# State-space heads: C used raw, one state product per pair of heads, its decay applied afterwards

**Profiler page.** How to read it: one execution, slowest core, us unless ns; L and a number is a source line. 1 busy time by engine, 2 the same in 40 slices (tenths; PEclk the granted TensorE clock), 3 DMA queues, 4 the chain that set the end, 5 groups by cost and what they waited for, 6 DMA issues and landing times.

```text
span 3713.3 us, 54469 instructions
## 1 busy us (share of the span) xinstructions
PE 3336.4 (90%) x21318; PEld 3148.5 (85%) x21318; DVE 1435.5 (39%) x2140; ACT 1026.1 (28%) x1411; POOL 337.6 (9%) x255
## 2 busy tenths in 40 slices
PE   7984779799989999999899965697999899999997
PEld 6973449698989999999889955696989899999996
DVE  1565544614442212212603446856244522122126
ACT  2122442523241111111413325434232411111112
POOL 1674101000200000000100020010001000000001
PEclk9987999999999999999999988899999999999998
DMA  4673751226111111111122114322261111111112
GB/s 133 197 247 111 231 178 58 83 76 233 40 34 50 47 45 45 46 45 43 39 87 68 51 48 167 118 79 79 80 239 40 34 45 46 45 49 48 45 38 59
DMA packets 366743, 319.90 MB, mean 86 GB/s; under 512 B 19680, under 2 KB 308881, under 8 KB 366211
## 3 DMA queue, kind: packets, MB, share of 16 engines
q1 hardware_dynamic: 346527, 295.66, 25.5%
q10 hardware_dynamic: 19940, 21.96, 1.8%
q0 software_dynamic: 144, 0.52, 0.0%
HBM read 287.69 MB, written 30.74 MB: 86 GB/s over the span
## 4 chain that ended last, share of the span: by engine, by line
PE 79%; DVE 9%; issue 4%; DMA 3%; ACT 3%; POOL 1%; SPq 1%; DVEq 0%; ACTq 0%; POOLq 0%
PE ps L329 66%; PE ps L1696 2%; POOL kpage L1111 1%; PE ps L344 1%; PE ps L1432 1%; DVE spl_w L314 1%; PE ps L988 1%; PE ps L1674 1%; PE ps L716 1%; PE ps L1058 1%; PE ps L1038 1%; DMA vpage<-in_cache_fox_v 1%; DVE prob L1003 1%; ACT x L1491 1%; DVE x L1477 1%
## 5 line engine op out<-in xcount | busy, mean ns | idle before, releaser
L329 PE MATMUL ps<-xs,spl_w 128*128 128x344 f32 x12456 | 1987.2, 322 | 28.2 <-DVE xs L500 11.6
L329 PEld LDWEIGHTS ps<-xs,spl_w 128*128 128x128 f32 x12456 | 1981.7, 190 | 30.6 <-issue 19.2
L314 DVE TENSOR_TENSOR spl_w<-raw_w,spl_w 128x1024 fp32r<-128x1024 f32 x268 | 334.8, 1249 | 755.1 <-ACT spl_w L310 751.2
L329 PE MATMUL ps<-hs,spl_w 128*128 128x344 f32 x3168 | 500.6, 320 | 0.0
L329 PEld LDWEIGHTS ps<-hs,spl_w 128*128 128x128 f32 x3168 | 499.8, 188 | 0.0
L310 ACT CAST spl_w<-raw_w 128x1024 fp32r<-128x1024 f32 x268 | 279.4, 1043 | 352.1 <-PE ps L329 333.5
L1912 DVE TENSOR_TENSOR sum_x<-sq,ps 128x1032 f32<-128x1032 f32 x44 | 54.1, 1229 | 351.4 <-PE ps L329 351.4
L1896 ACT CAST hs<-sum_x 128x1032 f32 (+1 forms) x44 | 46.5, 1056 | 472.1 <-DVE sum_x L1912 472.1
L1111 POOL TENSOR_TENSOR kpage<-kpage,qb 128x1024 f32<-128x1024 f32 x64 | 154.8, 2443 | 97.4 <-DMA kpage<-in_cache_fox_k 97.3
L1416 POOL MEMSET sum_x<- 128x1032 f32 x6 | 5.8, 961 | 1731.5 <-DVE hs L1914 1438.2
L1382 DVE SCALAR_TENSOR_TENSOR x<-x,ps 128x1032 f32 (+1 forms) x48 | 58.9, 1228 | 264.4 <-PE ps L329 264.4
(11 more groups left out here) (385 smaller groups left out, 2865.3 us busy)
## 6 DMA issues: line engine op xcount, KB each, us to landing
kpage<-in_cache_fox_k SPq DMA_DIRECT2D x128, 256.0 KB, 3.4
vpage<-in_cache_fox_v SPq DMA_DIRECT2D x128, 256.0 KB, 3.0
raw_w<-in_w_gate SPq DMA_DIRECT2D x44, 512.0 KB, 3.8
raw_w<-in_w_up SPq DMA_DIRECT2D x44, 512.0 KB, 3.8
mkv<-in_cache_mem_k SPq DMA_DIRECT2D x16, 1024.0 KB, 8.5
raw_w<-in_w_down SPq DMA_DIRECT2D x32, 512.0 KB, 3.8
raw_w<-in_w_in_cd SPq DMA_DIRECT2D x28, 512.0 KB, 3.8
spill_d<-acc ACTq DMA_DIRECT2D x16, 516.0 KB, 2.7
```

Of the source, the lines that this page charges most:

```text
L314: dve.tensor_tensor(spl_w[:, s, 1], raw_w[:, s], spl_w[:, s, 0].bitcast(F32), ALU.subtract).then_inc(lo_ready, 1)
L329: mm = pe.matmul(ps[:, 3 * s + t, 0:width], spl_w[:, s, a, k], part[:, k, width * t:width * (t + 1)], start=(k == 0 and step == 0), stop=( ...
```

**Old kernel.**

| what | before |
|---|---|
| time, median of 3 runs | 3720.2 us (3716.58 to 3721.86) |
| the profiled execution: its time, its span | 3715.0 us, 3713.3 us |
| TensorE, VectorE, ScalarE, GpSimd busy, share of the span | 90%, 39%, 28%, 9% |
| 2155 to 2215 us (preparation, states): TensorE, VectorE, ScalarE, GpSimd busy | 42.05, 34.20, 9.22, 19.86 us of 60 |
| 2215 to 2291 us (heads): the same | 38.27, 58.02, 52.10, 0.00 us of 76 |
| granted TensorE clock, in the two stretches | 0.91, 0.75 |
| DMA: share of the time and GB/s, in the two stretches | 0.10 and 31, 0.32 and 112 |

**Reference program.**

```python
def _ssd(xdt, da, bm, cm, h0):
    ...
    acs = jnp.cumsum(ac, axis=2)
    causal = jnp.tril(jnp.ones((lc, lc), bool))[None, None, :, :, None, None]
    seg = jnp.exp(jnp.where(causal, acs[:, :, :, None] - acs[:, :, None, :], -jnp.inf))
    cb = jnp.einsum('bctgn,bcsgn->bctsg', cc, bc)
    y_diag = jnp.einsum('bctsg,bctsgr,bcsgrp->bctgrp', cb, seg, xc)
    decay_to_end = jnp.exp(acs[:, :, -1:] - acs)
    chunk_states = jnp.einsum('bclgn,bclgr,bclgrp->bcgrpn', bc, decay_to_end, xc)
    chunk_decay = jnp.exp(acs[:, :, -1])
    ...
    y_off = jnp.einsum('bclgn,bcgrpn,bclgr->bclgrp', cc, h_prev, jnp.exp(acs))
    y = (y_diag + y_off).reshape(b, nc * lc, nh, hp)[:, :l]
    return y, h_last.reshape(b, nh, hp, ns)
```

**Change tried.** The product with the state takes C as it is, for both heads of a pair at once (128 columns of the state instead of two times 64), into PSUM banks of its own. VectorE scales that product by `exp(acs)` of the pair (`past`), where the decay rows of the two heads lie on 64 partitions each, adds skip term and inner product (`within`), and then the scaled part (`y`); the first block has no state before it. The rows for the drops have four buffers, in other memory than before, and are loaded beside the decay rows: pair `c + 1`'s rows are issued ahead of pair `c`'s decay rows. ScalarE makes both drops of even pairs and one of odd pairs; VectorE makes the other. ScalarE's copy of the last state moves behind pair 0's exponentials and goes to `hprev`. `bc_row` and `ctail` move under the last part of `hprev`, and the wait for their stores moves from `xdt` to the state of block 6. The removed helpers and heads stand above, and are cut here to "...".

```diff
--- before
+++ after
@@ -225,6 +225,7 @@
         hprev = sb("hprev", [P, NT, SI], F32, xs_area)
         xs_area.close()
         xs_area = ExitStack()
+        under_rows = sb("under_rows", [P, 14, SI], F32, xs_area)
         bc_row = sb("bc_row", [DECB, 2 * SG * SN], F32, xs_area)
         ctail = sb("ctail", [CONVW - 1 + DECB, CCH], F32, xs_area)
         xs_area.close()
@@ -2190,7 +2191,6 @@
                 dve.wait_ge(sem("cb_products"), q + 1)
                 dve.tensor_tensor(cbT[:, g, i0:i0 + 4], ps[:, 6 + q % 2, :].rearrange("p (i n) -> p i n", n=P),
                                   causal[:].unsqueeze(1).to_broadcast([P, 4, P]), ALU.mult).then_inc(sem("cb_ready"), 1)
-            dve.wait_ge(sem("cd_rows_stored"), 1)
             for i in range(NT):
                 dve.wait_ge(sem("xT_nat"), i + 1)
                 b = 2 * (i % 2)
@@ -2225,6 +2225,8 @@
             dve.wait_ge(sem("dec_ready"), 2)
             for i in range(NT):
                 h = hprev[:, i].rearrange("p (h d) -> p h d", h=SH)
+                if i == NT - 2:
+                    dve.wait_ge(sem("cd_rows_stored"), 1)
                 if i:
                     dve.wait_ge(sem("state_ready"), i)
                     then(dve.tensor_tensor(h, hprev[:, i - 1].rearrange("p (h d) -> p h d", h=SH),
@@ -2258,130 +2260,180 @@
         def act_states(act):
             act.wait_ge(pe_steps, step("lastT_ready"))
             act.wait_ge(sem("state_products"), NT)
-            act.copy(work[:, 1], ps[:, 4:6, :].rearrange("p a n -> p (a n)")).then_inc(act_steps, mark("last_ready"))
+            act.copy(hprev[:, NT - 1], ps[:, 4:6, :].rearrange("p a n -> p (a n)")).then_inc(act_steps, mark("last_ready"))
             act.wait_ge(act_steps, step("last_ready"))
             act.dma_start(O["ssm_state_prompt"][0, 0].rearrange("(c r) p n -> (r p) c n", r=2),
-                          work[:, 1].rearrange("p (c n) -> p c n", c=DC)).then_inc(sem("last_stored"), 16)
+                          hprev[:, NT - 1].rearrange("p (c n) -> p c n", c=DC)).then_inc(sem("last_stored"), 16)
+
+        def in_two(ap):
+            return ap.rearrange("p (a n) -> p a n", a=2)
+
+        def upper(t):
+            return t[:, :, DC // 2:DC].rearrange("p a k n -> p a (k n)")
+
+        m_buf = [in_two(head_too[:, 0]), upper(beside_halves), in_two(acc[:, 0, 0:SEQ]), in_two(acc[:, 1, 0:SEQ])]
+        row_buf = [upper(raw_w), in_two(head_too[:, 1]), in_two(work[:, 0]), in_two(work[:, 1])]
+        decay_buf = [xbc[:, 8, 0:SEQ], xbc[:, 9, 0:SEQ]]
+
+        def block_of(ap, i):
+            return ap[:, i // 4, P * (i % 4):P * (i % 4 + 1)]
+
+        def diag_ps(c):
+            return ps[:, 4 * (c % 2):4 * (c % 2) + 2, :]
+
+        def past_ps(c):
+            return ps[:, 4 * (c % 2) + 2:4 * (c % 2) + 4, :]
+
+        def seg_exp(h):
+            return 3 * (h // 2) + h % 2 + 1
+
+        def decay_exp(c):
+            return 3 * c + 3
+
+        def later_tokens(ap):
+            return ap.rearrange("p a n -> p (a n)")[:, P:SEQ]

         def sp_heads(sp):
...
+            g = G0["cd_out_d"]
+            sp.wait_ge(hi_ready, 2 * g + 1)
+            sp.wait_ge(lo_ready, 2 * g + 1)
+            sp.wait_ge(tile_done, 2 * g)
+
+            def rows(c):
+                if c == 1:
+                    sp.wait_ge(sem("state_products"), NT)
+                for h in (2 * c, 2 * c + 1):
+                    if c >= 2:
+                        sp.wait_ge(sem("head_exp"), seg_exp(h - 4))
+                    sp.dma_start(row_buf[h % 4], in_two(acs_d[h:h + 1, :].to_broadcast([P, SEQ]))).then_inc(page_loaded[h % 4], 16)
+
+            def decays(c):
+                if c == 0:
+                    sp.wait_ge(sem("xT_nat"), NT)
+                    sp.wait_ge(sem("cb_ready"), 4)
+                if c >= 2:
+                    sp.wait_ge(sem("y_ready"), c - 1)
+                for r in range(2):
+                    sp.dma_start(decay_buf[c % 2][SD * r:SD * (r + 1)],
+                                 acs_d[2 * c + r:2 * c + r + 1, :].to_broadcast([SD, SEQ])).then_inc(sem(f"row_loaded{c % 2}"), 16)
+
+            rows(0)
+            decays(0)
+            rows(1)
+            decays(1)
+            rows(2)
+            for c in range(2, SH // 2):
+                if c + 1 < SH // 2:
+                    rows(c + 1)
+                decays(c)
+
+        def on_scalar(h):
+            return h % 2 == 1 or h // 2 % 2 == 0
+
+        def act_drop(act, h):
+            act.wait_ge(page_loaded[h % 4], 32 * N_STEP // 2 + 16 * (h // 4 + 1))
+            if h == 1:
+                act.wait_ge(lo_ready, 2 * G0["cd_out_d"] + 1)
+            if h >= 4:
+                act.wait_ge(sem("head_products"), h // 2 - 1)
+            elif h >= 2:
+                act.wait_ge(sem("state_products"), NT)
+            for i in range(NT):
+                ins = act.activation(block_of(m_buf[h % 4], i), block_of(row_buf[h % 4], i), ACT.Relu, bias=acs_n[:, i, h:h + 1], scale=-1.0)
+            chain(act, "act")(ins)
+
+        def act_seg(act, h):
+            if not on_scalar(h):
+                act.wait_ge(sem("head_diff"), h // 4 + 1)
+            act.activation(m_buf[h % 4], m_buf[h % 4], ACT.Exp, scale=-1.0 if on_scalar(h) else 1.0).then_inc(sem("head_exp"), 1)
+
+        def act_decay(act, c):
+            act.wait_ge(sem(f"row_loaded{c % 2}"), 16 * (FH // 2 + 2 * (c // 2) + 2))
+            act.activation(decay_buf[c % 2], decay_buf[c % 2], ACT.Exp).then_inc(sem("head_exp"), 1)

         def act_heads(act):
...
+            for c in range(SH // 2):
+                for h in (2 * c, 2 * c + 1):
+                    if on_scalar(h):
+                        act_drop(act, h)
+                        if h % 2 == 1 and not on_scalar(h - 1):
+                            act_seg(act, h - 1)
+                        act_seg(act, h)
+                act_decay(act, c)
+                if c == 0:
+                    act_states(act)
+
+        def dve_heads(dve):
+            def diff(h):
+                dve.wait_ge(page_loaded[h % 4], 32 * N_STEP // 2 + 16 * (h // 4 + 1))
                 if h >= 4:
...
+                    dve.wait_ge(sem("head_products"), h // 2 - 1)
                 for i in range(NT):
...
+                    ins = dve.tensor_scalar(block_of(m_buf[h % 4], i), block_of(row_buf[h % 4], i), acs_n[:, i, h:h + 1], 0.0,
                                             ALU.subtract, ALU.min)
                 ins.then_inc(sem("head_diff"), 1)

...
             def masked_in(h):
...
+                dve.wait_ge(sem("head_exp"), seg_exp(h))
+                m = m_buf[h % 4].rearrange("p a (i n) -> p a i n", n=P)
+                dve.tensor_tensor(m, m, cbT[:, h // (SH // SG)].rearrange("p (a i) n -> p a i n", a=2), ALU.mult).then_inc(sem("m_ready"), 1)
+
+            def past(c):
+                dve.wait_ge(sem("past_products"), c + 1)
+                dve.wait_ge(sem("head_exp"), decay_exp(c))
+                e = decay_buf[c % 2][:, P:SEQ]
+                dve.tensor_tensor(e, e, later_tokens(past_ps(c)), ALU.mult).then_inc(sem("y_part"), 1)
+
+            def within(c):
+                dve.wait_ge(sem("head_products"), c + 1)
+                dve.scalar_tensor_tensor(out=xbc[:, c, 0:SEQ], in0=xbc[:, c, 0:SEQ], scalar=dskip[:, c:c + 1],
+                                         in1=diag_ps(c).rearrange("p a n -> p (a n)"), op0=ALU.mult, op1=ALU.add).then_inc(sem("y_part"), 1)

             def y(c):
...
+                dve.wait_ge(sem("y_part"), 2 * c + 2)
+                dve.tensor_tensor(xbc[:, c, P:SEQ], xbc[:, c, P:SEQ], decay_buf[c % 2][:, P:SEQ], ALU.add).then_inc(sem("y_ready"), 1)
+
             for c in range(SH // 2):
...
                 masked_in(2 * c)
...
+                if c + 1 < SH // 2 and not on_scalar(2 * c + 2):
+                    if c == 0:
+                        dve.wait_ge(sem("state_products"), NT)
                     diff(2 * c + 2)
+                if c:
+                    within(c - 1)
                 masked_in(2 * c + 1)
                 if c:
                     y(c - 1)
+                past(c)
+            within(SH // 2 - 1)
             y(SH // 2 - 1)

         def pe_heads(pe):
+            def past(c):
+                if c == 1:
+                    pe.wait_ge(act_steps, step("last_ready"))
+                if c >= 2:
+                    pe.wait_ge(sem("y_ready"), c - 1)
+                for i in range(1, NT):
+                    mm = pe.matmul(block_of(past_ps(c), i), hprev[:, i - 1, P * c:P * (c + 1)],
+                                   xbc[:, 10 + 2 * c // (SH // SG), P * i:P * (i + 1)], start=True, stop=True)
+                mm.then_inc(sem("past_products"), 1)
+
+            past(0)
             for c in range(SH // 2):
...
                 pe.wait_ge(sem("m_ready"), 2 * c + 2)
...
                 for i in range(NT):
...
+                    for r in range(2):
+                        h = 2 * c + r
```

(45 more changed lines are left out.)

**After the run.** New time over old: 0.9927, so faster.

The changed kernel takes 3691.59 us (median of 4 runs, 3689.59 to 3693.87), against 3718.4 us (3716.58 to 3721.86) for the kernel before in the same series: 26.8 us less, a ratio of 0.9927 with a 95% interval of 0.991 to 0.9944. The profiled execution has a span of 3690.1 us, against 3713.3 us.

A forecast was written before the change was run, and what follows sets the result against it. VectorE and ScalarE, waiting for rows, bound the heads: last state copied near 2210, 46.4 us for seven pairs, 7 for waits, 3 to 4 for the last mask and product; gv load near 2267, 24 us earlier. Expected 3697 us, within 3685 to 3710.

The forecast's parts named there:

- everything behind the heads starts with the `gv` load: End of the heads: the last head product releases this load, which was to start near 2267 us, 24 us earlier.
- `xdt` without the wait would come 7 us sooner: Ahead of the heads: xdt could start near 2173 us instead of 2180.14, ending the states some 7 us earlier.
- a loss of a microsecond or two: TensorE clock: a lower clock might give back a microsecond or two of the earlier gv load.
- pair 0's loads, drops and exponentials would run under the sum of the states: Start of the heads: pair 0's row work overlaps the state sums; before, first rows landed only at 2224.41 us.
- 46.4 us for seven pairs: ScalarE in the heads: seven pairs, at 8.0 us for an even pair and 5.6 for an odd one.
- 7 us of waits on decay rows: ScalarE in the heads: 7 us added to the seven pairs' work for decay rows that are issued late.
- forecast at 6.7 us a pair: VectorE in the heads: 6.7 us a pair on average where it had 7.8.
- The step that fell short: Decay rows in the heads: issued late, after the addition two pairs back, as reason for 7 us of waits.
- the growth of the transfers from 1 to 1.5 MB a pair: Row loads in the heads: transfers grow from 1 to 1.5 MB a pair; no time was given for it.
- The strongest way to the other side: Decay-row loop in the heads: once per pair, 12 us each, giving 3728 us; slower by over 0.2% had chance 0.03.

**Why the prediction was right, and where it was not.**

The main cause of the 26.8 us: two thirds are won ahead of the work per pair. With the wait of `xdt` for the stores and the late start of the head rows both put back, the kernel took 3711.1 us, 8.8 us under the kernel before; 18.0 us hang on these two parts, 8.8 us on the new work per pair. Each of the two parts put back alone costs 10.5 us (3703.6 and 3703.7 us). The medians of the kernel before differ by up to 3 us between the series; by the start of the `gv` load in the profiles the two parts are worth 21.5 of 28.3 us.

The forecast was 3697 us, 3685 to 3710; it is 3691.6 us. The step "everything behind the heads starts with the `gv` load" held: that load starts 28.3 us sooner, counted from ScalarE's last copy of `gv` ahead of the heads, where the forecast had 24. The distance from it to the end grew by only 0.8 us.

- The forecast said that `xdt` without the wait would come 7 us sooner. It came 7.6 us sooner, and the last state was copied 9.7 us sooner. The other 2.1 us are transposes: while `xdt` waited, TensorE stood still and the granted clock fell to 0.53 from 2177 to 2187 us, where one group of eight transposes took 1.97 us; in the changed kernel it is 1.00 and such a group takes 1.09 us. With the wait for the stores put back alone the clock fell to 0.54 and the last state came 9.5 us later again. The forecast had the clock as a loss of a microsecond or two; here it was a gain.
- The forecast said that pair 0's loads, drops and exponentials would run under the sum of the states. They did: ScalarE ended pair 0 at 2204.1 us, 6.5 us ahead of the copy of the last state. With the late start put back, pair 1's first drop began 13.8 us after that copy, and not 1.0. The forecast read 2224.41 us as the landing of the first rows in the kernel before; that is head 1's row. Head 0's row had landed by 2215.38 us, when VectorE began its drop. The sum does not use this reading.
- The forecast gave ScalarE 46.4 us for seven pairs and 7 us of waits on decay rows. From pair 1's first drop to the last decay exponential it was 53.2 us, of which 8.0 us were such waits. The 7 us were not worked out from rows, so that they came near is partly luck. VectorE, forecast at 6.7 us a pair, had room: it was busy for 45.9 of the 55 us from 2212 to 2267.
- The step that fell short is the reason given for those waits: that decay rows are issued late, after the addition two pairs back. The chain of waits of the changed kernel shows just that (an addition ends at 2227.77 us, decay rows are issued at 2227.79 us), but it is not the whole limit. With a third buffer, which lifts that condition, the kernel took 3690.7 us and ScalarE still waited 6.0 us for decay rows. With these also issued first it took 3692.0 us and no decay exponential waited, but the drops waited 6.5 us for their rows instead; 4.5 us of this was for one row, issued 3.8 us later than in the changed kernel and 4.2 us longer under way. The forecast named the growth of the transfers from 1 to 1.5 MB a pair and gave it no price. The rows do take longer: the DMA engines were busy for 0.60 of the time from 2212 to 2267 us, against 0.33 in the heads before, and the median time from issue to landing of a head's row went from 3.5 to 5.4 us. How the 8.0 us divide between late issue and slow landing no run shows.
- The strongest way to the other side was a loop from decay rows over exponential, scaling and addition back to decay rows, once per pair, 12 us each. The loop is on the chain of waits of the changed kernel, but with two buffers it goes round once for two pairs, in 16.6 us (decay rows issued at 2227.79 and at 2244.42 us), 8.3 us a pair. With the decay rows issued ahead of the next pair's rows, and nothing else changed, the kernel took 3703.9 us: the next pair's rows, and not the decay rows alone, then wait for the addition, and the round takes 19.2 us. So the order of issue is worth 13.7 us by the medians and 9.9 us by the start of the `gv` load, no less than the 8.8 and 6.8 us that are left for the new work per pair, of which this order is a part.

The Trainium skill says in "DMA: Bandwidth & Descriptors", section "Issuing engines are not separate DMA queues", that DMAs started by different engines run on the same 16 DMA engines and interleave there. The trace agrees: ScalarE's store of the last state took 7.2 us beside SyncE's rows, and 3.2 us with the late start of the rows put back.

What stays open: whether ScalarE or VectorE would set the pace of the pairs if the rows took no time, since no run took the transfers away; and what raw C, the one product per pair and the four row buffers are each worth, since only the order of issue was undone by itself.

**What to carry to other kernels.**

Work that stands behind a store only because two tensors share memory, and work that needs no result of the stage before it, are the cheap gains beside a chain of small stages: undo them one by one and all together, and the rest is what the new arithmetic is worth. Where loads of several kinds go through one queue in program order, put those whose condition comes first ahead; a load whose buffer is freed late holds up all that stand behind it. A further buffer won nothing here, where the transfers took longer as soon as they were issued earlier: look at the time from issue to landing before and after, not only at the time of issue.

**What was not expected of the hardware.**

A stop of TensorE cost more than the stop: it stood still for 7.8 us until the first `xdt` product, after that the granted clock was 0.53 for a while, and eight transposes took 1.97 us in place of 1.09.

Where rows broadcast to many partitions made up most of the transfers, the DMA engines were full at a lower rate than with plain loads. The stretches of the changed kernel from 2212 and from 2268 us (the columns as above; the share and GB/s are last); the first moves rows and the store of the last state, the second `gv` and `gu`:

```profile
2212.00:2222.00 10.00, 6.09 (x82) 5.41 (x81) 8.55 (x12) 9.33 (x23) 0.00 (x0) 1.00 0.92 290
...
2268.00:2280.00 12.00, 7.42 (x20) 4.76 (x21) 1.92 (x2) 2.02 (x2) 0.00 (x0) 0.86 0.96 369
```

At a share of 0.92 they moved 290 GB/s, at 0.96 it was 369 GB/s. The store of the last state shared the first stretch and took 7.2 us from issue to landing, where it took 3.2 us before. It is not what lowers the rate: in the run with a third decay buffer, from 2222 to 2230 us, when the store had landed, rows alone filled the engines (a share of 1.01) at 253 GB/s.
